# Mixture-of-experts tiles: token rows picked by TensorE from SBUF, and copies set ahead of weight splits

### What does this kernel compute?

```python
def swiglu(h, w_gate, w_up, w_down):
    return (jax.nn.silu(h @ w_gate) * (h @ w_up)) @ w_down

def moe_swiglu(h, w_router, we_gate, we_up, we_down):
    b, s, d = h.shape
    t = h.reshape(b * s, d)
    logits = (t @ w_router).astype(F32)
    top_val, top_idx = lax.top_k(logits, TOP_K)
    gates = jax.nn.softmax(top_val, axis=-1)
    combine = jnp.einsum('tk,tke->te', gates, jax.nn.one_hot(top_idx, N_EXPERTS, dtype=F32))
    y = jnp.zeros_like(t)
    for e in range(N_EXPERTS):
        y = y + combine[:, e:e + 1].astype(t.dtype) * swiglu(t, we_gate[e], we_up[e], we_down[e])
    return y.reshape(b, s, d)
```

### What was edited?

Token rows of the narrow tiles and of wide tiles 1 and 2 are no longer loaded: VectorE makes a 0/1 matrix (NSEL, WSEL) from the token keys, and TensorE multiplies the rows in SBUF (O) by it, 16 products in place of 8 transposes. The rows of tiles after wide 2 are still loaded, one such load being made in the loop. Wide 0's result is scattered in narrow 0 and not in wide 1, and narrow 1's columns are made in narrow 0 and not in wide 1. In wide tiles MCOMB is made one stage earlier. In narrow tiles 0 and 4 the copy of the result (NY) goes ahead of the splits of the next weights, and VectorE's splits after narrow 4 go behind its additions to X.

```diff
-        SCATTERS = {1: [0], 2: [1, "wide"], 3: [2], 4: [3]}
+        SCATTERS = {0: ["wide"], 1: [0], 2: [1, "wide"], 3: [2], 4: [3]}
...
-            def narrow_rows(j):
-                if j >= 2:
-                    sp.wait_ge(n_turned, n_turned_0 + j - 1)
-                at_row = (NARROW_BLOCK + j) * 128
-                sp.dma_start(NX[j % 2], rows[at_row:at_row + N_ROWS, :]).then_inc(n_row_in, 16)
...
-            load_wide(0, None, first_rows)
+            load_wide(0, None)
             sp.wait_ge(list_set, 1)
-            load_narrow(0, 0, lambda: wide_rows(1))
-            load_wide(1, 0, lambda: None)
-            load_narrow(1, 1, rows_2)
+            load_narrow(0, 0)
+            load_wide(1, 0)
+            load_narrow(1, 1)
...
                 hidden_copy(LAST)
-                next_splits()
                 act.wait_ge(n_eaten, (j + 1) * MOE_CHUNKS)
                 act.wait_ge(n_mg, n_mg_0 + j + 1)
                 if j >= 4:
                     act.wait_ge(ns_made, steps_made(j))
                 nc.scalar.activation(NY[j % 4], bank[6][:, :], ACT.Copy, scale=NMG).then_inc(n_y, 1)
+                next_splits()
...
-                scatters = not (isinstance(w, int) and w == 0)
+                scatters = not isinstance(w, int)
...
-                    if j == 1:
-                        dve.wait_ge(m_ct, w + 1)
-                        nc.vector.tensor_reduce(MG, bank[5][:, 0:S], AX.X, ALU.add)
-                        nc.vector.tensor_scalar(MCOMB, bank[5][:, 0:S], 0.0, None, ALU.is_gt).then_inc(m_ctc, 1)
...
                     if j == 0 and scatters:
-                        add_rows(dve, ws_made, w * 2, ws_added, (6, 7), 1)
+                        add_rows(dve, ws_made, w * 2 - 2, ws_added, (6, 7), 1)
+                    if j == 0:
+                        dve.wait_ge(m_ct, w + 1)
+                        nc.vector.tensor_reduce(MG, bank[5][:, 0:S], AX.X, ALU.add)
+                        nc.vector.tensor_scalar(MCOMB, bank[5][:, 0:S], 0.0, None, ALU.is_gt).then_inc(m_ctc, 1)
...
+            def one_in(out, k, of, made):
+                for tt in range(TT):
+                    last = nc.vector.tensor_scalar(out[:, tt, :], of, KS[:, tt, k:k + 1], ones[:, 0:1], ALU.is_equal, ALU.mult)
+                last.then_inc(made, 1)
...
-            narrow_tile(4, nothing)
-            split_until(dve, N0 + SPLIT - 1)
-            add_to_x(dve, 4, lambda: dve.wait_ge(m_s, 1), T6)
+            narrow_tile(4, nothing, nothing)
+            add_to_x(dve, 4, lambda: dve.wait_ge(m_s, 1), T6, beside=lambda: split_until(dve, N0 + 1))
...
-            def turn_narrow(j):
-                pe.wait_ge(n_row_in, n_row_in_0 + 16 * (2 if j < 2 else j + 1))
+            def select_narrow(j):
+                pe.wait_ge(rows_scaled, 2)
+                pe.wait_ge(n_sel, n_sel_0 + j + 1)
                 if j:
                     pe.wait_ge(n_x, n_x_0 + j)
                 for k in range(KD):
-                    last = nc.tensor.transpose(bank[1][:, N_ROWS * k:N_ROWS * k + N_ROWS], NX[j % 2][:, k * 128:k * 128 + 128],
-                                               ident[0:N_ROWS, 0:N_ROWS])
+                    for tt in range(TT):
+                        last = nc.tensor.matmul(bank[1][:, N_ROWS * k:N_ROWS * k + N_ROWS], O[:, tt, k * 128:k * 128 + 128],
+                                                NSEL[:, tt, :], start=tt == 0, stop=tt == 1, skip_group_check=True)
                 last.then_inc(n_turned, 1)
+
+            def select_wide(w):
+                pe.wait_ge(w_sel, w_sel_0 + w)
+                for k in range(KD):
+                    for tt in range(TT):
+                        last = nc.tensor.matmul(gathered_at(k, TURN_N), O[:, tt, k * 128:k * 128 + 128], WSEL[:, tt, :],
+                                                start=tt == 0, stop=tt == 1, skip_group_check=True)
+                    if k % 4 == 3:
+                        last.then_inc(m_x, 2)
...
-            wide_tile(0, nothing, lambda: turn_narrow(0))
-            narrow_tile(0, 2, lambda: turn_rows(pe, 1, TURN_N))
-            wide_tile(1, lambda: after_narrow(0, 1, 1), lambda: turn_narrow(1))
+            wide_tile(0, nothing, lambda: select_narrow(0))
+            narrow_tile(0, 2, turn_1)
+            wide_tile(1, lambda: after_narrow(0, 2, 1), nothing)
```

More of the change, by code:

```diff
@@ L1112, in build @@
         n_silu, n_mul, n_T, n_hT, n_selg = ffn_silu, ffn_mul, ffn_T, ffn_Th, ffn_Tl
-        n_ct, n_y, n_mg, n_x, n_turned, n_row_in = st_v, st_w, st_sp, x_lower, up_ps, small_in
+        n_ct, n_y, n_mg, n_x, n_turned, n_sel, w_sel = st_v, st_w, st_sp, x_lower, up_ps, x_in, small_in
         n_landed = list(piece_in.values()) + [lam_in, rel_in]
@@ L1117, in build @@
         n_silu_0, n_mul_0, n_T_0, n_hT_0, n_selg_0 = 12, 12, 6, 6, 6
-        n_ct_0, n_y_0, n_mg_0, n_x_0, n_turned_0, n_row_in_0 = 8, 8, 8, 8, 6, 48
+        n_ct_0, n_y_0, n_mg_0, n_x_0, n_turned_0, n_sel_0, w_sel_0 = 8, 8, 8, 8, 6, 32, 48
         flatP = P[:, :, :].rearrange("p t n -> p (t n)")
@@ L1160, in build @@
         assert at_[0] <= 5120 + 1024
-        NX = [P[0:N_ROWS, 1, 2048 + D * b:2048 + D * b + D] for b in range(2)]
+        NSEL = P[:, 1, 2048:2176].rearrange("p (t s) -> p t s", t=2)
+        WSEL = P[:, 1, 2176:2432].rearrange("p (t s) -> p t s", t=2)
         XN32 = [P[:, 1, 1024 + 512 * b:1536 + 512 * b].rearrange("p (k r) -> p k r", k=KD) for b in range(2)]
@@ L1165, in build @@
         NY = [KT_FLAT[:, 512 * b:512 * b + 512] for b in range(4)]
-        NCOMB = [MSEL[:, :, :].rearrange("p t s -> p (t s)"), O[:, 0, 0:S]]
+        NCOMB = [MSEL[:, :, :].rearrange("p t s -> p (t s)"), P[:, 1, 2432:2432 + S]]
         MX = P[:, 1, 4096:5120]
@@ L1611, in turn_rows @@
         def turn_rows(pe, w, banks):
-            pe.wait_ge(row_in, 16 * w)
+            pe.wait_ge(row_in, 16 * w - 32)
             for k in range(8):
@@ L1732, in wide_rows @@
             def wide_rows(w):
+                sp.wait_ge(rows_sent, 64)
                 sp.wait_ge(m_x, w * 4)
-                sp.dma_start(MX, blocks[w, :, :] if isinstance(w, int) else
-                             blocks[bass.ds(w, 1), :, :].rearrange("w p n -> p (w n)")).then_inc(row_in, 16)
-            def narrow_rows(j):
-                if j >= 2:
-                    sp.wait_ge(n_turned, n_turned_0 + j - 1)
-                at_row = (NARROW_BLOCK + j) * 128
-                sp.dma_start(NX[j % 2], rows[at_row:at_row + N_ROWS, :]).then_inc(n_row_in, 16)
+                sp.dma_start(MX, blocks[bass.ds(w, 1), :, :].rearrange("w p n -> p (w n)")).then_inc(row_in, 16)
             def expert_of(k):
@@ L1747, in expert_of, with load_wide @@
                                              min_val=0, max_val=NEXP - 1), 1)
-            def load_wide(w, after_narrow, late):
+            def load_wide(w, after_narrow):
                 e = expert_of(w)
@@ L1757, in load_wide, with load_narrow @@
                     sp.dma_start(slot_ap(n, *expert_chunk(n)), expert_rows(e, c)).then_inc(landed[n % RING], 16)
-                    if c == 32:
-                        late()
-            def load_narrow(j, after_wide, late):
+                    if c == 32 and not isinstance(w, int):
+                        wide_rows(w + 1)
+            def load_narrow(j, after_wide):
                 e = expert_of(TILE_MAX + j)
@@ L1791, in _ @@
             with sp.Fori(WIDE - 1, tiles) as w:
[L1792 to L1795, removed]
+                load_wide(w, 1)
+            load_narrow(2, last_tile)
+            load_narrow(3, None)
+            load_narrow(4, None)
             for n in range(N0, len(stream)):
@@ L2623, in _, with wide_tile @@
             nc.vector.reciprocal(MM[:, :, 3], MM[:, :, 3]).then_inc(gates_made, 1)
-            def wide_tile(w, begin, before_end):
+            def wide_tile(w, begin, after_gates, before_end):
                 begin()
@@ L2634, in wide_tile @@
                 last.then_inc(m_selg, 1)
+                after_gates()
                 def hidden_lo(f):
@@ L2647, in wide_tile @@
                     if j == 0 and scatters:
-                        add_rows(dve, ws_made, w * 2 - 1, ws_added, (6, 7), 0)
-                    if j == 1:
-                        dve.wait_ge(m_ct, w + 1)
-                        nc.vector.tensor_reduce(MG, bank[5][:, 0:S], AX.X, ALU.add)
-                        nc.vector.tensor_scalar(MCOMB, bank[5][:, 0:S], 0.0, None, ALU.is_gt).then_inc(m_ctc, 1)
+                        add_rows(dve, ws_made, w * 2 - 3, ws_added, (6, 7), 0)
                     if j:
@@ L2678, in narrow_columns, with narrow_tile @@
                                         vec_rows("od_ffn").unsqueeze(2).to_broadcast([128, KD, N_ROWS]), ALU.mult).then_inc(n_x, 1)
-            def narrow_tile(j, at_end):
+            def narrow_tile(j, after_gates, at_end):
                 if j:
@@ L2706, in nothing, with select_1, select_2 @@
                 pass
+            def one_in(out, k, of, made):
```

(47 more changed lines are left out.)

### What does the profiler show before the change?

How to read it: one execution, slowest core, us unless ns; L and a number is a source line. 1 busy time by engine, 2 the same in 40 slices (tenths; PEclk the granted TensorE clock), 3 DMA queues, 4 the chain that set the end, 5 groups by cost and what they waited for, 6 DMA issues and landing times.

```text
span 1945.7 us, 22875 instructions
## 1 busy us (share of the span) xinstructions
PE 1784.9 (92%) x8884; PEld 1255.9 (65%) x8884; DVE 1017.3 (52%) x1480; ACT 833.1 (43%) x1122; POOL 110.6 (6%) x111
## 2 busy tenths in 40 slices
PE   8999999999999999977999789988777879999998
PEld 6887888888888778324783257823222238888877
DVE  7666766554577688205881068811000014467686
ACT  4544676534456567104670056700000015555564
POOL 0000310000000460000000000000000000200002
PEclk9999999999999999999999999999999989999999
DMA  9863746555552499999899998999999995624500
GB/s 367 305 221 119 219 157 223 184 184 193 159 190 91 148 357 395 380 408 389 325 358 382 397 408 327 364 375 410 411 391 412 414 369 174 215 88 148 184 1 33
DMA packets 170257, 529.09 MB, mean 272 GB/s; under 512 B 12497, under 2 KB 23781, under 8 KB 155814
## 3 DMA queue, kind: packets, MB, share of 16 engines
q1 hardware_dynamic: 164912, 514.27, 70.8%
q10 hardware_dynamic: 3990, 9.15, 1.3%
q0 software_dynamic: 1248, 4.21, 0.7%
HBM read 517.62 MB, written 9.98 MB: 271 GB/s over the span
## 4 chain that ended last, share of the span: by engine, by line
PE 67%; DMA 22%; DVE 5%; ACT 2%; issue 1%; POOL 1%; SPq 0%; POOLq 0%; DVEq 0%; ACTq 0%
PE bank L567 17%; PE bank L569 17%; PE bank L568 17%; DMA ring<-in_od_we_down 9%; DMA ring<-in_od_we_up 8%; DMA ring<-in_od_we_gate 5%; PE bank L3303 4%; PE bank L793 1%; PE bank L780 1%; PE bank L3326 1%; DVE WL L1400 1%; PE bank L385 1%; ACT WH L1396 1%; PE bank L813 1%; PE bank L811 1%
## 5 line engine op out<-in xcount | busy, mean ns | idle before, releaser
L1400 DVE TENSOR_TENSOR WL<-ring,WH 128x2048 fp32r<-128x2048 f32 (+1 forms) x260 | 586.0, 2266 | 253.0 <-ACT WH L1396 251.9
L1396 ACT ACTIVATE WH<-ring 128x2048 fp32r<-128x2048 f32 x261 | 491.9, 1894 | 273.1 <-PE bank L569 241.5
L567 PE MATMUL bank<-WH,XTH 128*128 128x512 f32 (+1 forms) x1288 | 511.9, 397 | 19.6 <-ACT KT L2202 8.3
L569 PE MATMUL bank<-WH,XTL 128*128 128x512 f32 (+1 forms) x1288 | 503.6, 391 | 0.0
L568 PE MATMUL bank<-WL,XTH 128*128 128x512 f32 (+1 forms) x1288 | 503.2, 391 | 0.0
L3303 PE MATMUL bank<-ring,P 128*64 128x512 f32 (+1 forms) x1280 | 266.2, 548 | 66.1 <-DMA ring<-in_od_we_gate 38.1
L567 PEld LDWEIGHTS bank<-WH,XTH 128*128 128x128 f32 x1288 | 245.9, 191 | 78.1 <-issue 15.8
L569 PEld LDWEIGHTS bank<-WH,XTL 128*128 128x128 f32 x1288 | 245.0, 190 | 51.1
L568 PEld LDWEIGHTS bank<-WL,XTH 128*128 128x128 f32 x1288 | 245.6, 191 | 48.6 <-issue 0.7
L3303 PEld LDWEIGHTS bank<-ring,P 128*64 128x64 f32 x1280 | 84.9, 136 | 235.9 <-issue 108.4
L2699 DVE TENSOR_TENSOR QT<-bank,QT 128x512 f32<-128x512 f32 (+1 forms) x20 | 12.5, 625 | 401.0 <-PE bank L3303 401.0
(11 more groups left out here) (504 smaller groups left out, 1551.7 us busy)
## 6 DMA issues: line engine op xcount, KB each, us to landing
ring<-in_od_we_gate SPq DMA_DIRECT2D x112, 1024.0 KB, 11.3
ring<-in_od_we_up SPq DMA_DIRECT2D x112, 1024.0 KB, 12.5
ring<-in_od_we_down SPq DMA_DIRECT2D x112, 1024.0 KB, 12.9
ring<-in_w_in SPq DMA_DIRECT2D x18, 1024.0 KB, 8.4
ring<-in_fox_w_in SPq DMA_DIRECT2D x16, 1024.0 KB, 6.4
ring<-in_nsa_w_in SPq DMA_DIRECT2D x14, 1024.0 KB, 5.0
ring<-in_w_ada SPq DMA_DIRECT2D x12, 1024.0 KB, 10.1
ring<-in_ev_w_in SPq DMA_DIRECT2D x12, 1024.0 KB, 5.1
```

The costliest lines, as they stand in the source:

```text
L567: nc.tensor.matmul(out, x[0], wt[0][:, k, :], start=start, stop=False, skip_group_check=check)
L569: return nc.tensor.matmul(out, x[1], wt[0][:, k, :], start=False, stop=stop, skip_group_check=check)
L1396: nc.scalar.activation(wh, slot_ap(n, nk, width), ACT.Copy).then_inc(hi_made, 1)
L1400: nc.vector.tensor_tensor(wl, slot_ap(n, nk, width), wh.bitcast(F32), ALU.subtract).then_inc(lo_made, 1)
```

### How long did it take before?

| what | value |
|---|---|
| time, median of 3 | 1947.01 us (1946.99 to 1948.97) |
| the profiled execution | 1947.49 us, span 1945.7 us |
| PE busy | 1784.9 us (92%) |
| DVE, ACT busy | 1017.3 us, 833.1 us |
| expert weights | 336 loads of 1024 KB |
| row loads | 3 of 512 KB (wide), 5 of 256 KB (narrow) |

### What did the forecast say?

The prediction took DMA to bound narrow tiles and TensorE wide 1. Its terms, 5.7 + 6 + 3 + 4 + 4.2 - 1.5 = 21.4 us saved, gave 1925.5 us, range 1914 to 1937.

### Did it help?

New time over old: 0.9898, so faster.

The median fell from 1947.22 us to 1928.29 us (1925.09 to 1929.25, four runs), 18.9 us less; the ratio is 0.9898, 95% interval 0.9881 to 0.9915. The profiled execution has a span of 1926.9 us, before 1945.7 us.

A forecast was written before the change was run, and what follows sets the result against it.

The forecast's parts named there:

- narrow tiles are bound by DMA and wide 1 by TensorE: Expert stage: DMA sets the pace in narrow tiles at 411 GB/s; TensorE in wide 1, busy 49.46 of 50 us.
- Bytes: Two wide 512 KB and five narrow 256 KB row loads go: 2.36 MB at 411 GB/s, 5.7 us, counted whole.
- Waits for the scatter matrix MCOMB: Three TensorE waits in wide tiles, 7.0 us, go; 6 counted, as the one in wide 0 precedes nearly full DMA.
- Result copy into wide 1: Seam into wide 1: of TensorE's 8.3 us wait for the copy standing behind splits, only 3 us come back.
- Result copy at the last seam: Ahead of the last scatter: of a 6.3 us wait for the copy, 4 us counted, since passed splits remain.
- TensorE work out of wide 1: Four scatters at 600 ns and eight turns at 229 ns move from wide 1 to narrow 0, gaining 4.2 us.
- Picks: 16 picks replacing 8 turns lengthen wide 0 by up to 3.6 us, 1.5 counted; elsewhere they fall in narrow tiles.
- the way to the slower side: Picks and scatter bunched ending narrow 0 delay ring slots, breaking the DMA stream at seams: about 1952 us; slower, chance 0.04.

### Why was the prediction right in its time and wrong in half its terms?

The forecast was 1925.5 us, 21.4 us less than before, in a range of 1914 to 1937 us; measured were 1928.29 us, 18.9 us less. The main cause is that TensorE's waits and small work left the wide tiles, where it is the limit. Wide 1 fell from 128.7 to 120.8 us and wide 2 from 130.0 to 126.3 us; making the scatter matrix MCOMB late again, alone, cost 10.6 us by the medians (7.6 us in the profiled spans), and making it early, with the result copies first, gained 12.1 us on the old kernel. Dropping the row loads was worth 9.8 us, measured by issuing them again unused, but the products that pick the rows instead took much of it back: with half of them left out the kernel was 9.1 us faster.

- That narrow tiles are bound by DMA and wide 1 by TensorE was right as a picture: DMA at 401 GB/s in narrow 0, TensorE busy 50.00 of 50 us in wide 1.
- Bytes, forecast 5.7 us: mis-sized, measured 9.8 us. The price per byte missed that a 256 KB load onto 64 partitions held up the weight stream for 2.5 to 3.0 us; onto 128 partitions, in pieces of 2 KB and not 4 KB, it was 0.66 us, and all unused loads then cost 6.6 us. The two loads in wide 0, counted whole, showed no cost.
- Waits for the scatter matrix MCOMB, forecast 6 us: right in mechanism, low in size. The three waits summed to 7.0 us again when MCOMB was late, and the time rose by 7.6 to 10.6 us. The price of the waits left out the clock: in the kernel before, the products behind each wait ran 0.43 us apart in place of 0.23, at a granted clock of 0.50, which cost 3.4 us over the three. Behind the wait in wide 1:

```profile
942.45 0.63 PE L568 MATMUL bank<-WL,XTH 128*128 128x512 f32 x1
942.88 0.63 PE L569 MATMUL bank<-WH,XTL 128*128 128x512 f32 x1
```

- Result copy into wide 1, forecast 3 us: right for the seam as it was, and failed in the changed kernel. On the old kernel, with only the order changed, the wait at this seam fell from 8.3 to 5.0 us and narrow 0 was 3.3 us shorter. In the changed kernel the first product came only 0.6 us earlier, and with the copies last again the tiles on both sides were as long within 0.1 us. The picks had moved the end of narrow 0 back, and behind it splits and copy need the same 5 us in either order.
- Result copy at the last seam, forecast 4 us: 3.8 us up to the next stage's first product, then 2.1 us given back, as its low parts come later. Both copies together were worth 1.2 us by the medians. The scatter ahead of the seam ran in 1.98 us where it took 3.78 us after a wait of 6.3 us: six instructions of 64x512 at half clock (granted 0.50, 1.2 GHz) before, at full clock (1.00, 2.4 GHz) after. The Trainium skill, page TensorE: Matmul & The Clock Gate, section "Part 1: The HAM clock gate", says that an idle TensorE drops to 1.2 GHz and a busy one returns to 2.4 GHz; the trace agrees at this seam.
- TensorE work out of wide 1, forecast 4.2 us: met, by luck. The forecast summed four scatters of 600 ns and eight turns of 229 ns. The trace has eight scatters 0.43 us apart, 3.4 us, and eight turns that take 0.6 us together: 4.1 us of the 7.9 us by which wide 1 shrank. The wait of 2.3 us for MCOMB and 1.4 us of half clock behind it, in the scatter matrix's own eight products (1.34 us in place of 0.86) and the five after them, make up the rest. The scatter was not put back alone, so its share is read and not tested.
- Picks, forecast to cost 1.5 us in wide 0 and nothing elsewhere, "The picks elsewhere fall in narrow tiles": this is the step that failed. TensorE has room in a narrow tile on average, but not in its last six chunks. Two picks of 7.3 us just ahead of them left a backlog of 3.4 us over the old transposes; with half of each pick left out (the rows of the second 128 tokens) there was none, and narrow 0 and 1 were 3.7 and 3.2 us shorter. The single picks at the ends of narrow 2 and 3, which another narrow tile follows, mostly hid: halving both gave 0.9 us. It is the mechanism that was named as the way to the slower side, at a smaller size.

So the total came near by luck, through errors that cancel: the gains of the loads were forecast 4 us and those of MCOMB 2 to 5 us too low, those of the copies 6 us too high, and the cost of the picks 8 us too low, by half of each pick alone. The single effects do not add up to 18.9 us (10.6 + 9.8 + 1.2 + 4.1 - 9.1 = 16.6 us). They share seams: the copy is hidden behind the picks, for one. And what the other half of each pick cost was not measured.

### What carries over to other kernels?

An engine that is busy 80% of a DMA-bound stretch has room only where enough of the stretch is left to catch up; put extra work early in it, not ahead of its last few chunks, where the seam to the next stage turns it into time. The scatters of wide 0, 3.4 us in the first half of narrow 0, left no backlog at its end: with halved picks the way from the picks to the last product was 14.97 us, against 15.05 us before. Count a small transfer that shares a queue with a saturated stream by the delay it makes in the stream's spacing, not by its bytes, and let it cover all 128 partitions (here in pieces of 2 KB). A small operation that another engine waits for belongs ahead of queued bulk work on its engine, but a wait that vanishes is a gain only as far as the next input is already there.

### What did the runs show of the hardware?

A load of 256 KB onto 64 partitions of 4 KB delayed a saturated stream by 2.5 us (partitions 64 to 127) and 2.96 us (0 to 63); the same bytes as 128 pieces of 2 KB delayed it by 0.66 us. The DMA engines were shown busy all the while, at less throughput. Windows of the run with 64 partitions, then of the one with 128, around the load:

```profile
1410.00:1415.00 5.00, 3.74 (x16) 0.79 (x12) 0.44 (x1) 0.00 (x0) 0.00 (x0) 1.00 1.05 286
```

```profile
1410.00:1415.00 5.00, 4.55 (x22) 1.27 (x20) 1.29 (x2) 0.00 (x0) 0.00 (x0) 1.00 1.03 404
```

The Trainium skill, page SBUF — State Buffer, section "Door 1: The DMA port swizzle", says that bandwidth goes by how many of 16 ports the partitions reach, and that partitions 0 to 63, like 64 to 127, reach 8 of them. By that rule the load would run at half rate, an estimate of 1.3 us; the trace agrees in direction and for both halves alike, but the delay is about twice that, and the measurement decides. The run length changed with the partitions (4 KB to 2 KB), so the share of either, and what the rest is, stay open.

A pick into 64 columns took as long as one into 128 (3.68 and 3.84 us for 32 instructions): both are 115 to 120 ns per instruction, so the narrow tile's half width saved nothing. In both the weight loads filled the time, busy 3.65 us each; that they set the pace is a reading and was not tested.
